# The next layer's modulation granules moved into the attention stretch of a two-layer encoder kernel

**Profile.** How to read it: one execution, slowest core, us unless ns; L and a number is a source line. 1 busy time by engine, 2 the same in 40 slices (tenths; PEclk the granted TensorE clock), 3 DMA queues, 4 the chain that set the end, 5 groups by cost and what they waited for, 6 DMA issues and landing times.

```text
span 1121.8 us, 14750 instructions
## 1 busy us (share of the span) xinstructions
PE 1021.8 (91%) x6008; PEld 690.2 (62%) x6008; DVE 483.1 (43%) x1109; ACT 303.6 (27%) x565; POOL 2.7 (0%) x10
## 2 busy tenths in 40 slices
PE   5999999999999999879989999999999979977676
PEld 3755658888886555435467555788888855533234
DVE  2144587446363333223231447865372544222224
ACT  3232231251403332223242212332431043212122
POOL 0000000000000000000000000000000000000000
PEclk8999999999999999999999999999999989989998
DMA  9973445654757999999996233557285589999993
GB/s 374 393 305 111 190 167 196 237 226 175 291 211 325 428 427 428 428 428 427 427 427 240 105 133 150 225 226 274 101 324 211 215 327 429 428 427 426 428 427 142
DMA packets 24251, 332.62 MB, mean 297 GB/s; under 512 B 2816, under 2 KB 3072, under 8 KB 4224
## 3 DMA queue, kind: packets, MB, share of 16 engines
q1 hardware_dynamic: 24192, 331.76, 72.2%
HBM read 330.70 MB, written 1.05 MB: 296 GB/s over the span
## 4 chain that ended last, share of the span: by engine, by line
PE 73%; DMA 19%; ACT 2%; DVE 2%; SPq 2%; issue 1%; another core or an unknown queue 0%; DVEq 0%
PE pair L567 16%; PE pair L623 13%; DMA extra<-in_w_down 9%; PE pair L713 8%; PE pair L881 7%; DMA ring<-in_w_gu 4%; PE pair L846 4%; PE pair L909 4%; PE pair L899 4%; PE pair L589 3%; DMA ring<-in_w_down 3%; DMA ring<-in_w_in 3%; PE pair L817 3%; PE pair L786 2%; PE pair L632 2%; SPq L476 2%
## 5 line engine op out<-in xcount | busy, mean ns | idle before, releaser
L567 PE MATMUL pair<-hT,ring 128*128 128x256 f32 x832 | 182.0, 380 | 0.0
L567 PEld LDWEIGHTS pair<-hT,ring 128*128 128x128 f32 x832 | 157.6, 190 | 23.5 <-issue 2.4
L623 PE MATMUL pair<-ring,hT 128*128 128x512 f32 (+1 forms) x384 | 150.9, 549 | 3.1 <-DVE gate L1311 3.1
L881 PE MATMUL pair<-ring,qT 128*32 128x512 f32 x736 | 93.0, 643 | 27.9 <-DMA ring<-in_w_gu 27.9
L623 PEld LDWEIGHTS pair<-ring,hT 128*128 128x128 f32 x384 | 70.4, 190 | 73.3 <-issue 73.2
L846 PEld LDWEIGHTS pair<-gate,hT 128*128 128x128 f32 x640 | 79.4, 203 | 21.0 <-issue 21.0
L846 PE MATMUL pair<-gate,hT 128*128 128x128 f32 x640 | 84.7, 289 | 1.8 <-issue 0.9
L881 PEld LDWEIGHTS pair<-ring,qT 128*32 128x32 f32 x736 | 23.0, 114 | 84.5 <-issue 63.5
L1564 DVE SCALAR_TENSOR_TENSOR xT<-pair,mod,xT 128x256 f32<-128x256 f32 x144 | 59.7, 478 | 22.9 <-PE pair L909 21.7
L909 PE MATMUL pair<-gate,bT 128*128 128x256 f32 x288 | 66.6, 384 | 0.0
L909 PEld LDWEIGHTS pair<-gate,bT 128*128 128x128 f32 x288 | 53.2, 190 | 21.6 <-issue 15.1
(11 more groups left out here) (288 smaller groups left out, 1213.7 us busy)
## 6 DMA issues: line engine op xcount, KB each, us to landing
ring<-in_w_gu SPq DMA_DIRECT2D x39, 2048.0 KB, 29.4
extra<-in_w_gu SPq DMA_DIRECT2D x25, 2048.0 KB, 29.2
ring<-in_w_ada SPq DMA_DIRECT2D x24, 2048.0 KB, 7.7
ring<-in_w_down SPq DMA_DIRECT2D x19, 2048.0 KB, 30.6
ring<-in_w_in SPq DMA_DIRECT2D x14, 2048.0 KB, 35.9
extra<-in_w_down SPq DMA_DIRECT2D x13, 2048.0 KB, 33.5
ring<-in_w_gates SPq DMA_DIRECT2D x12, 2048.0 KB, 8.2
ring<-in_w_branch SPq DMA_DIRECT2D x6, 2048.0 KB, 7.4
```

Source lines behind the costliest of these rows:

```text
L567: m = mm(dst[:, j * S:(j + 1) * S], w[:, k, j * P:(j + 1) * P], rhs[:, k, :], start=k == 0, stop=k == KD - 1)
L623: m = mm(dst[:, 512 * t:512 * t + n], hT[:, k, t * P:t * P + P], w[:, k, :], start=k == 0, stop=k == KD - 1)
L881: m = mm(psum[1][CAP * e:CAP * e + CAP, 0:512], hg[:, k, CAP * e:CAP * e + CAP], w[:, k % 2, e, :], start=k == 0, stop=k == KD - 1)
```

**Old kernel.**

- median of 3 runs: 1127.57 us (1127.49 to 1128.19)
- profiled execution, its span: 1123.83 us, 1121.8 us
- granted TensorE clock, mean: 0.975 of full speed
- busy: TensorE, VectorE, ScalarE: 91%, 43%, 27% of the span
- fetched over the span: 332.62 MB, mean 297 GB/s
- fetch rate at 250 to 300 us: 7, 210, 259, 373, 102 GB/s in steps of 10 us
- fetch rate at 300 to 350 us: 437, 202, 102, 367, 136 GB/s in steps of 10 us
- fetch rate at 370 to 500 us: 428 GB/s
- expert visits, first layer: from 365.8 us to 571 us
- expert visits, second layer: from 915.3 us to 1106 us
- `weighed_sum`, one operation (L1186): 752 ns, 84 of them

**Reference program.**

```python
for l in range(DEPTH):                                   # DEPTH = 2
    mod = cond @ w_ada[l] + b_ada[l]                     # 1024 x 6144 weights
    shift1, scale1, gate1, shift2, scale2, gate2 = jnp.split(mod[:, None, :], 6, axis=-1)
    h = rms_norm(x, norm_attn_g[l]) * (1.0 + scale1) + shift1
    x = x + gate1 * mixer_block(h, ...)                  # HGRN2, windowed and selected attention
    h = rms_norm(x, norm_ffn_g[l]) * (1.0 + scale2) + shift2
    x = x + gate2 * moe_ffn(h, ...)                      # router, then the experts of each token
return rms_norm(x, final_norm_g)
```

**Change tried.** The next layer's ada0 to ada3 are contracted on VectorE between the steps of the two attentions. All sums up to ada9 keep a place of their own: two in `kT`, eight in `extra0`, the heads' buffer, which is therefore read until `colB`. The fetch order is now the order of reading, so no expert granule goes ahead of the mixer's. In both layers the columns `colB` come after the last transposes, and ada10's sum comes before the last merge.

```diff
-ADA_B = [4, 5, 6, 7, 8, 9]
+def ada_b(l):
+    ahead = [(l + 1, n) for n in range(4)] if l + 1 < DEPTH else []
+    return [(l, 4), (l, 5), (l, 6), (l, 7)] + ahead[:3] + [(l, 8), (l, 9)] + ahead[3:]
...
-              "wB", "ada8", "ada9", "gC0", "gC1", "wC", "out0", "ada10", "out1", "ada11"]
-    return [(l, name) for name in mixers] + [(m, f"ada{n}") for m, n in ada_c(l)[2:]]
+    return (first + own("in1", "in2", "in4", "in5", "in6", "in7", "ada4", "ada5", "in3", "gA0", "gA1", "ada6", "wA", "gB0", "ada7")
+            + ahead(0) + ahead(1) + own("gB1") + ahead(2) + own("wB", "gC0", "ada8", "ada9", "gC1") + ahead(3)
+            + own("ada10", "wC", "out0", "ada11", "out1"))
...
-        early = [(l, 0, "gu0")] + tail[0:6] + [(l, 0, "gu1"), (l, 0, "gu2")] + tail[6:]
-        order += g[:at] + early + [(l, n, piece) for n in range(NG) for piece in PIECES if (l, n, piece) not in early]
+        order += granules(l) + [(l, n, piece) for n in range(NG) for piece in PIECES]
...
-            free[RING] = (read_at[(l, "in3")] + 0.5, (l, "feat3"))
+            free[RING] = (read_at[(l, "gC1")] + 0.5, (l, "colB"))
             free[RING + 1] = (read_at[(l, "gC0")] + 0.5, (l, "CS3"))
-            free[RING + 2] = (read_at[(l, "gC0")] + 0.6, (l, "CV3"))
+            free[RING + 2] = (read_at[(l, "gC1")] + 0.6, (l, "CV3"))
...
-        acc = words(kT, 1024).rearrange("p (i n) -> p i n", i=2)
+        sums = [words(kT, 512, 512 * i) for i in range(2)] + [words(extra0, 512, 512 * i) for i in range(8)]
...
-                    summed_rows(l, pair)
+                    for pair in pairs:
+                        summed_rows(l, pair)
                     weigh(0)
                     turn(1); scores(3); weigh(1)
                     cols_unit(l, f"g{x}1", hT)
-                    if later:
-                        later()
-                    turn(2); turn(3); weigh(2); weigh(3)
+                    for pair in last_pairs:
+                        summed_rows(l, pair)
+                    turn(2); turn(3)
+                    if x == "C":
+                        ada_columns(l, "colB", "adaB", len(BATCHES[l, "adaB"]), 64)
+                    weigh(2); weigh(3)
...
-                ada_rows(l, "adaC", batch, 2, len(batch))
                 pe.wait_ge(*ada_read(batch[1]))
-                add_partitions(bank(l, "adaC"), 0, late_sums, len(batch) == 2).then_inc(full_of(l, "adaC"), 1)
+                add_partitions(bank(l, "adaC"), 0, late_sums, True).then_inc(full_of(l, "adaC"), 1)
...
-                    for n in later:
-                        sum_b(l, n)
+                    sum_b(l, *later)
                     filled(dv, l, f"{x}T0"); maxes(2)
                     filled(dv, l, f"{x}T1"); maxes(3); normal(2); normal(3)
-                attention("B", (const("b0"), const("b1")), "A", (7,))
-                attention("C", (score0, score1), "B", (8, 9))
-                add_ada(l, "colB", [(l, 4, 6, 0)])
+                    sum_b(l, *last)
+                ahead = l + 1 < DEPTH
+                attention("B", (const("b0"), const("b1")), "A", (3, 4) if ahead else (3,), (5, 6) if ahead else ())
+                attention("C", (score0, score1), "B", (7, 8) if ahead else (4, 5), (9,) if ahead else ())
+                add_ada(l, "colB", [(l, 4, 4, 0), (l + 1, 0, 3, 4), (l, 8, 2, 7), (l + 1, 3, 1, 9)] if ahead else [(l, 4, 6, 0)])
+                if ahead:
+                    set_gain1(l + 1)
...
+                filled(dv, l, "gC1")
+                weighed_sum((l, "ada10"), late_sums[0])
                 merge("C", 0); merge("C", 1)
...
-                filled(dv, l, "gC1")
+                weighed_sum((l, "ada11"), late_sums[1])
                 for i in range(2):
-                    weighed_sum((l, f"ada{10 + i}"), late_sums[:, i, :])
```

More of the change, by code:

```diff
@@ L68, with ahead, own @@
 PIECES = [f"gu{i}" for i in range(KD // 2)] + [f"dn{i}" for i in range(FB)]
-ADA_B = [4, 5, 6, 7, 8, 9]
+def ada_b(l):
+    ahead = [(l + 1, n) for n in range(4)] if l + 1 < DEPTH else []
+    return [(l, 4), (l, 5), (l, 6), (l, 7)] + ahead[:3] + [(l, 8), (l, 9)] + ahead[3:]
 READ = {"gu0": "gu0_read", "gu1": "gu1_read", "gu2": "gu2_read", "gu3": "hidden_full", "dn0": "dn0_read", "dn1": "down_done"}
-def ada_c(l):
-    return [(l, 10), (l, 11)] + ([(l + 1, n) for n in range(4)] if l + 1 < DEPTH else [])
 def granules(l):
-    first = ["ada0", "ada2", "in0", "ada1", "ada3"] if l == 0 else ["in0"]
-    mixers = first + ["in1", "in2", "in4", "in5", "in6", "in7", "ada4", "ada5", "in3", "gA0", "ada6", "gA1", "wA", "ada7", "gB0", "gB1",
-              "wB", "ada8", "ada9", "gC0", "gC1", "wC", "out0", "ada10", "out1", "ada11"]
-    return [(l, name) for name in mixers] + [(m, f"ada{n}") for m, n in ada_c(l)[2:]]
+    def ahead(n):
+        return [(l + 1, f"ada{n}")] if l + 1 < DEPTH else []
+    def own(*names):
+        return [(l, name) for name in names]
+    first = own("ada0", "ada2", "in0", "ada1", "ada3") if l == 0 else own("in0")
+    return (first + own("in1", "in2", "in4", "in5", "in6", "in7", "ada4", "ada5", "in3", "gA0", "gA1", "ada6", "wA", "gB0", "ada7")
+            + ahead(0) + ahead(1) + own("gB1") + ahead(2) + own("wB", "gC0", "ada8", "ada9", "gC1") + ahead(3)
+            + own("ada10", "wC", "out0", "ada11", "out1"))
 def fetch_order():
@@ L90, in fetch_order @@
     for l in range(DEPTH):
-        g = granules(l)
-        at = g.index((l, "out0"))
-        tail = g[at:]
-        early = [(l, 0, "gu0")] + tail[0:6] + [(l, 0, "gu1"), (l, 0, "gu2")] + tail[6:]
-        order += g[:at] + early + [(l, n, piece) for n in range(NG) for piece in PIECES if (l, n, piece) not in early]
+        order += granules(l) + [(l, n, piece) for n in range(NG) for piece in PIECES]
     return order
@@ L132 @@
 for _l in range(DEPTH):
-    BATCHES[_l, "adaB"] = [(_l, f"ada{n}") for n in ADA_B]
-    BATCHES[_l, "adaC"] = [(m, f"ada{n}") for m, n in ada_c(_l)]
-WEIGHED = [item for l in range(DEPTH) for item in BATCHES[l, "adaB"] + BATCHES[l, "adaC"][:2]]
+    BATCHES[_l, "adaB"] = [(m, f"ada{n}") for m, n in ada_b(_l)]
+    BATCHES[_l, "adaC"] = [(_l, "ada10"), (_l, "ada11")]
+WEIGHED = [item for l in range(DEPTH) for item in BATCHES[l, "adaB"] + BATCHES[l, "adaC"]]
 ADA_INNER = [item for batch in BATCHES.values() for item in batch if item not in WEIGHED and (item != batch[-1] or item[0])]
 LAST_ROW = max(len(batch) for batch in BATCHES.values()) - 1
+LAST_PE_ROW = 1
 GROUPS4 = [(hg, t) for t in range(TT) for hg in range(2)]
@@ L147, in attention_units @@
     return [(f"{x}S0", p), (f"{x}S1", q), (f"br{w}0", s), (f"br{w}1", p), (f"g{x}0", q), (f"{x}T0", s), (f"{x}S2", p), (f"{x}V0", 3),
-            (f"{x}T1", q), (f"{x}S3", s), (f"{x}V1", 3), (f"g{x}1", p)] + ([("colB", 3)] if x == "C" else []) + [
-            (f"{x}T2", q), (f"{x}T3", s), (f"{x}V2", 3), (f"{x}V3", p)]
+            (f"{x}T1", q), (f"{x}S3", s), (f"{x}V1", 3), (f"g{x}1", p),
+            (f"{x}T2", q), (f"{x}T3", s)] + ([("colB", 3)] if x == "C" else []) + [(f"{x}V2", 3), (f"{x}V3", p)]
 def layer_units(l):
@@ L159, in layer_units @@
             + attention_units("B", "A", 0) + attention_units("C", "B", 1)
-            + [("brC0", 2), ("brC1", 0), ("rbias", 3), ("out0", 1), ("out1", 2), ("rrows", 3), ("xt0", 0), ("xt1", 1), ("logits", 3), ("adaC", 4)]
-            + ([("places", 3), ("colC", 2)] if l + 1 < DEPTH else [("colC", 2), ("places", 3)]))
+            + [("brC0", 2), ("brC1", 0), ("rbias", 3), ("out0", 1), ("out1", 2), ("rrows", 3), ("xt0", 0), ("xt1", 1), ("logits", 3), ("adaC", 4),
+               ("colC", 2), ("places", 3)])
 UNITS = [((l, name), area) for l in range(DEPTH) for name, area in layer_units(l)]
@@ L284, in trunk @@
         lb = sb("lb", [P, 2, 2, AH])
-        condw = sb("condw", [P, KD, 32 + LAST_ROW])
+        condw = sb("condw", [P, KD, 32 + LAST_PE_ROW])
         cond = sb("cond", [P, KD])
@@ L358, in trunk @@
         rowsT = words(bT, S, 512)
-        acc = words(kT, 1024).rearrange("p (i n) -> p i n", i=2)
-        late_sums = words(hT, 1024).rearrange("p (i n) -> p i n", i=2)
+        sums = [words(kT, 512, 512 * i) for i in range(2)] + [words(extra0, 512, 512 * i) for i in range(8)]
+        late_sums = [words(hT, 512, 512 * i) for i in range(2)]
         unread = [words(gate, D, 1024), words(qT, D)]
@@ L534, in one_row @@
                     for j in range(4):
-                        m = mm(dst[32 * j:32 * j + 32, 0:512], condw[:, 2 * j + k, LAST_ROW - row:LAST_ROW + 32 - row], w[:, 2 * j + k, :],
+                        m = mm(dst[32 * j:32 * j + 32, 0:512], condw[:, 2 * j + k, LAST_PE_ROW - row:LAST_PE_ROW + 32 - row], w[:, 2 * j + k, :],
                                start=row == lo and k == 0, stop=True, skip_group_check=True)
@@ L541, in summed_rows, with add_partitions @@
                 pe.wait_ge(*ada_read(BATCHES[l, "adaB"][2 * pair + 1]))
```

(47 more changed lines are left out.)

**Outcome.** Run time went down by 0.62%.

| | before | after |
|---|---|---|
| median | 1128.19 us (7 runs, 1127.49 to 1132.81) | 1122.05 us (7 runs, 1119.32 to 1125.42) |
| ratio | | 0.9938, 95% interval 0.992 to 0.9957 |
| profiled execution, its span | 1123.83 us, 1121.8 us | 1125.42 us, 1123.6 us |

A forecast was written before the change was run, and what follows sets the result against it. The first layer was taken to end on its weight fetches, limited by eleven slots. From 1127.6 us, 6.4 us came off for its stream and 0.5 us for the second layer: 1120.7 us, between 1115.5 and 1125.0 us.

The forecast's parts named there:

- eleven slots fill early: First layer's expert fetches: nine granules issued before 347 us, slots 10 and 11 filled by about 358 us.
- the 17th granule goes out with the first group's last read: First layer's fetch queue: the 17th expert granule is issued at that read, 380.4 us before the change, 404.0 us in the forecast.
- the 18th waits for the third visit: First layer's fetch queue: after the 17th granule the next slot comes free only at 404.6 us, the second group being visited twice.
- not near 396 us: First layer's fetch queue after the change: it runs dry near 396 us and waits for a read to free a slot.
- 6.4 us less: First layer's expert stream: with the read at 404.0 us, the other 31 granules end 6.4 us earlier than before.
- the old kernel's backlog: First layer's fetch queue before the change: 13 granules ahead at 346.6 us kept it busy to 410.4 us.
- The term of the attentions: Mixer attentions: two more pairs of partition sums cost 0.98 us each, less about 0.98 us for columns behind the transposes.
- The earlier read: First layer, residual add to gather: 12.0 us without the four rows instead of 13.6 us, 1.6 us less.
- The second layer's 0.5 us: Second layer: the columns' new place gains about 0.5 us.
- given nothing in the sum: VectorE in the attentions: four added sums of 6.0 us fit in idle time and beside gate projections, counted as nothing.
- TensorE's 7.0 us of rows: First layer, before the gather: rival in the experiments that removing these rows made the gain, up to 7 us; no chance given.

**Why the prediction held, and which of its steps missed.**

The main cause of the outcome: 8.4 MB, 19.6 us of transfers at 428 GB/s, left the stretch after the first layer's mixer for a stretch where the fetch queue idled, and the first layer's expert stream ended 7.1 us sooner after the first visit (194.4 us instead of 201.5 us). From 300 to 350 us the queue now moved 360 GB/s instead of 249 GB/s. The prediction gave 1120.7 us, the changed kernel took 1122.05 us (ratio 0.9938), and 1121.69 us on another occasion (0.9933).

**Only a third of the removed transfers pays.** The prediction said that eleven slots fill early, that the 17th granule goes out with the first group's last read and the 18th waits for the third visit, because the second group is visited twice. This held: the queue stood still for about 6 us up to 411.3 us, at 30 GB/s from 405 to 410 us. It ran dry near 405 us and not near 396 us, as the first visit, whose read lets the queue go on, came 6.7 us later by the stamps than in the kernel before. The cause was shown from both sides. With the double visit moved from the second to the fourth group the standstill was gone and the stage from first visit to last landing took 187.2 us, with the time at the ratio 0.9893. With the four granules left out of the old kernel altogether, and nothing put in their place, the stage took the same 194.4 us and the time was 0.9951, not the 0.983 that 19.6 us would be. The move of the double visit alone, in the old kernel, gave 1.0004.

**The size of the whole, and some luck in it.** Forecast were 6.4 us less from in2's start to the end of the stream; the two profiles of the changed kernel show 5.4 us (501.95 us against 507.35 us) and 6.6 us. By stages the forecast comes to 1.0 us more in the mixer, 1.6 us less up to the first visit and 5.8 us less from there on; measured were 2.0 us more, 0.3 or 1.6 us less, and about 7 us less in both. So two misses cancel in part: the mixer cost 1.0 us more than forecast, and the old kernel's backlog was worth over 1 us more. The forecast had it end at 410.4 us. From the 18th issue to the last landing the changed kernel took 155.6 us, which counted back from the old kernel's last landing (567.31 us) puts the end of its backlog at 411.7 us, an estimate.

**The term of the attentions was mis-sized.** The prediction charged two pairs of partition sums, 0.98 us each, and took 0.98 us off for the columns, "now behind the transposes". The two pairs cost 0.86 us and 0.98 us more. The columns did not leave the chain: from the end of the last gate projection to the last weighing it took 4.35 us (0.98 sums, 1.90 transposes, 1.00 columns and 0.47 us of waiting) where it had been 3.22 us. The program has the columns between the transposes and the weighing on TensorE, so they stand in front of the weighing; and the program gives the weighing the same output buffer as the columns, so it also waits until VectorE has read them (0.40 us of the 0.47). In the old order the columns came before the transposes, and VectorE had read them by 297.2 us, 2 us before the weighing at 299.23 us. The first mixer came to 288.6 us in both profiles, 2.0 us more than the 286.65 us before, and not 1.0 us.

**The earlier read was half right.** From the residual addition to the gather the forecast was 1.6 us less, and 13.57 us became 11.99 us. But TensorE was busy for only 2.19 of the 5 us before 365 us, and its granted clock was 0.50, the lower level of 1.2 GHz, from 365 to 370 us, so the gather took 6.72 us instead of 5.28 us. The page "TensorE: Matmul & The Clock Gate" of the Trainium skill (section "What's actually happening") says that the array has these two clocks and drops to the lower one when it has been idle; the trace agrees. In the other profile of the unchanged new kernel the gather took 5.23 us and the first visit came at 17.6 us instead of 18.9 us, which is the forecast reduction. So this term is real and comes and goes with the clock. Whether the missing rows bring the low clock isn't shown: with rows in front the gather took 3.81, 5.16 and 5.28 us in three profiles, without them, or with them cut short, 5.23 to 6.72 us in five.

**The second layer's 0.5 us.** Its mixer from in2 to the last addition took 286.41 us after 286.66 us, a quarter of a microsecond, by the same mistake on the columns. Its first visit came 0.6 us later, by a gather of 5.79 us against 5.18 us.

**VectorE** had been given nothing in the sum. Two of the moved sums, 12 us of work, went where it had idled 12.30 us, and ended 0.50 us before its next operand was there; in front of the operations that follow the other two it still waited 2.36 us and 6.15 us for TensorE. All found room.

**TensorE's 7.0 us of rows** bought nothing in the old kernel. Cut there to about 1.2 us they left it at 1.0011, because its queue, by the count of granules issued, had a backlog until 410 us: before the change it never fell below 419 GB/s after 350 us. In the changed kernel the same work put back raised the ratio to 0.9978, and about two thirds of the gain were gone. The stream itself kept its gain (194.8 us); it hangs on the first visit there, which came 0.9 us later. The remaining 3.6 us of that run are not explained, so what the rows cost in the changed kernel stays open.

**What the sum did not hold.** In three of the four profiles of kernels with the change the in2 projection began at 62.1 to 65.0 us, in all four of those without it at 59.9 to 60.4 us. The change touches that stretch only in the width of two zeroed buffers, and one profile with the change had 59.9 us. In the first profile with the change the granted clock was 0.69 from 38 to 45 us, against 1.00 before. The profiled executions with 65.0 and 63.3 us took 3.4 and 2.4 us more than the medians of their kernel, which fits a delay that comes in some executions alone, but whether it belongs to the change is open. In the second layer the stage from first visit to last landing took 188.3 us in both profiles of the changed kernel and 187.4 us in the one of before; two other profiles with the old order have 188.2 and 188.8 us, so this is not the change's.

**What to carry to other kernels.**

Bytes taken out of a saturated stretch pay only until the ring of slots is full: follow the issues to the first place where the consumer frees nothing, here a group visited twice, and compare the stamp at which it frees a slot again with the end of the old backlog. The gain is that difference or the transfer time taken out, whichever is smaller: here some 7 us and not 19.6 us. Once a queue runs dry, the consumer's start becomes part of the path, and small work ahead of it, harmless before, counts in full. Work that is put behind another step of the same engine is hidden only if nothing waits behind it, on that engine or for the buffer that it fills.

**What the runs showed of the hardware.**

With its queue backed up, the fetch stream held 419 to 436 GB/s in stretches of 5 us from 350 to 420 us in the kernel before, and 427 to 428 GB/s over the longer ones up to 550 us, on one core. The page "DMA: Bandwidth & Descriptors" of the Trainium skill (section "Specifications") gives 435 GB/s as the ceiling of the fabric and about 358 GB/s as a core's share of the memory; the traces lie just below the first over the longer stretches, and above the second.

The gather of the first layer, the same 32 records, took in six profiles 3.81 us at a mean granted clock of 1.00, 5.16 us at 0.73, 5.23 us at 0.72, 5.28 us at 0.71, 6.26 us at 0.59 and 6.72 us at 0.55: the product stays at 3.7 to 3.8 us, so the clock accounts for the spread.

After a wait TensorE's next work came out longer in some profiles and not in others: the in3 projection took 13.99 us or 15.68 us, the last down projection's rest 1.92 us or up to 3.44 us, the first eight records of the in0 projection 1.99 us or up to 3.56 us. Each is 1 to 2 us, several can fall into one execution, and they are as large as the effects that the stages were compared for.
